# Four of five groups of a down projection in two passes of Strassen's scheme

### What is the reference?

```python
def conv_ffn(hn, w_up, w_fconv, w_down, prefix):
    up = hn @ w_up                                   # 2048 -> 2 * 5504
    up_c, state = causal_dwconv(up, prefix, w_fconv)
    g, u = jnp.split(up_c, 2, axis=-1)
    return (jax.nn.silu(g) * u) @ w_down, state      # 5504 -> 2048

    ffn, ffn_st = conv_ffn(rms_norm(x, norm_ffn), w_up, w_fconv, w_down, ffn_prefix)
    x = x + ffn
...
y_prompt = rms_norm(xp, final_norm)
```

### What does the change do?

The first group of eight chunks stays as plain matmuls. The groups 1 and 2, and then 3 and 4, are each taken as one matrix of 16 chunks, in eight rounds of two output tiles through Strassen's scheme. The rounds use the up projection's ring, its banks and one set of raw quarters (w_raw). A quarter is loaded in two pieces of 256 KB. The seven operands of the activations are loaded in halves of the tokens from the stored chunks, and summed and split beside the first group for the first pass, except T3 and B22; those of the second pass are loaded and built around the turn from the first pass to the second (`first` and `ends`). Two results of each round are added to x_t.

```diff
-DOWN = [(0, 1), (2,), (3, 4)]
-DOWN_AT = [4, 5, 0, 2, 1, 3, 4, 5, 0, 2]
+DOWN = [(0,)]
+PAIRED = [(1, 2), (3, 4)]
+QP = KD // 2
+QS = len(PAIRED) * QP
+QN = JF + QS
+DOWN_AT = {0: 4, 1: 5}
+BLOCKS = list(DOWN_AT)
+FREE_AT = 6
+S_ORDER = [[P_B11, P_NT1, P_NT2, P_T4, P_B21, P_T3, P_B22], [P_B11, P_NT1, P_NT2, P_B21, P_T3, P_B22, P_T4]]
+S_AT = [{P_B11: 0, P_B21: 1, P_NT1: 2, P_T4: 3, P_T3: 4, P_B22: 5, P_NT2: FREE_AT},
+        {P_B11: 0, P_T4: 1, P_NT1: 2, P_B22: 3, P_B21: 4, P_T3: 5, P_NT2: FREE_AT}]
+S_SEEN = [{P_B11: 32, P_B21: 32, P_NT1: 64, P_T4: 32, P_T3: 80, P_B22: 48, P_NT2: 32},
+          {P_B11: 64, P_T4: 64, P_NT1: 128, P_B22: 64, P_B21: 112, P_T3: 112, P_NT2: 64}]
+S_SUMS = [P_NT1, P_NT2, P_T4, P_T3]
+SUM_0, HI_0, LO_0 = KH, 2 * KH, 2 * KH
...
         def part_landed(q, r):
+            if q >= JF:
+                return 16 * (LANDED[r] + (JF + 1) // 2 + KD // RING + 2 * (q - JF + 1))
             return 16 * (q // 2 + 1 + (0 if q % 2 else LANDED[r]))
 
         def raw_set(q):
-            return w_raw if q % 2 == 0 else raw_far
+            return w_raw if q % 2 == 0 or q >= JF else raw_far
...
+            def down_quarter(q, r):
+
+                p, o = divmod(q - JF, QP)
+                m = 2 * o + (r in (R_A21, R_A22))
+                half_k = slice(0, 4 * P) if r in (R_A11, R_A21) else slice(4 * P, 8 * P)
+                for n, g in enumerate(PAIRED[p]):
+                    d = sp.dma_start(w_raw[:, r, 4 * P * n:4 * P * n + 4 * P], wall[U_FFN + g * FU + 4 * GRP + m][:, half_k])
+                    d.then_inc(landed[r], 16)
+
+            def operand_rows(p, i, place, k_half, n):
+
+                for u, g in enumerate(PAIRED[p]):
+                    c = GRP * g + 4 * k_half
+                    sp.dma_start(s_raw[S_AT[p][i]][:, place, 4 * u:4 * u + 4, :],
+                                 hidden_d[c:c + 4, :, n * TH:(n + 1) * TH].rearrange("c p t -> p c t")).then_inc(s_arrived(p, i), 16)
...
+            for d in range(RING, KD):
                 sp.wait_ge(lo_ready, U_FFN + d - RING + 1)
                 down_unit(d)
-                if d == 4 * RING:
+                if d == 5:
+                    operand_rows(0, P_NT1, 1, 0, 0)
+                    operand_rows(0, P_NT1, 0, 0, 1)
+                if d == 6:
+                    operand_rows(0, P_B11, 1, 0, 0)
+                if d == 7:
                     keep_hidden(JF - 1)
-                if d == len(DOWN[0]) * KD + RING:
-                    sp.wait_ge(half_used, 2 * (U_FFN + len(DOWN[0]) * KD))
-                    for b in range(6, 10):
-                        hidden_block(b)
+                    operand_rows(0, P_T4, 1, 1, 0)
+                    operand_rows(0, P_B21, 1, 1, 0)
+                if d == 8:
                     sp.wait_ge(stored, 48)
                     sp.wait_ge(h_out, 32 * JF)
-                    sp.dma_start(lh_in[:, :, :], hidden_d[NG * GRP:JF].rearrange("c p t -> p c t")).then_inc(hb_last, 16)
+                    operand_rows(0, P_NT2, 1, 1, 1)
+
+            for q in range(JF, QN):
+                last = NPROD * (q - 1)
+                turn = q == JF + QP
+                if q == JF:
+                    sp.wait_ge(lo_ready, U_FFN + KD - RING + R_A11 + 1)
+                else:
+                    if turn:
+                        sp.wait_ge(product, last + P_B11 + 1)
+                        operand_rows(1, P_B11, 1, 0, 0)
+                    sp.wait_ge(part_lo, last + P_NT2 + 1)
+                    sp.wait_ge(sum4, q)
+                down_quarter(q, R_A11)
+                if turn:
+                    sp.wait_ge(product, last + P_NT1 + 1)
+                    operand_rows(1, P_NT1, 1, 0, 0)
+                    operand_rows(1, P_NT1, 0, 0, 1)
+                    sp.wait_ge(product, last + P_NT2 + 1)
+                    operand_rows(1, P_NT2, 1, 1, 1)
+                if q == JF:
+                    sp.wait_ge(lo_ready, U_FFN + KD - RING + R_A21 + 1)
+                else:
+                    sp.wait_ge(part_lo, last + P_T3 + 1)
+                down_quarter(q, R_A21)
+                if turn:
+                    sp.wait_ge(product, last + P_B21 + 1)
+                    operand_rows(1, P_T4, 1, 1, 0)
+                if q > JF:
+                    sp.wait_ge(part_lo, last + P_B22 + 1)
+                    down_quarter(q, R_A12)
+                    if turn:
+                        sp.wait_ge(product, last + P_T3 + 1)
+                        operand_rows(1, P_B21, 1, 1, 0)
+                    sp.wait_ge(part_lo, last + P_T4 + 1)
+                    down_quarter(q, R_A22)
+                    if turn:
+                        sp.wait_ge(product, last + P_B22 + 1)
+                        operand_rows(1, P_T3, 1, 1, 1)
+                        operand_rows(1, P_T3, 0, 0, 1)
+                        sp.wait_ge(product, last + P_T4 + 1)
+                        operand_rows(1, P_B22, 1, 1, 1)
+                else:
+                    sp.wait_ge(lo_ready, U_FFN + KD)
+                    down_quarter(q, R_A22)
+                    down_quarter(q, R_A12)
+                    sp.wait_ge(half_used, 2 * (U_FFN + KD) - 1)
+                    operand_rows(0, P_T3, 1, 1, 1)
+                    operand_rows(0, P_T3, 0, 0, 1)
+                    sp.wait_ge(half_used, 2 * (U_FFN + KD))
+                    operand_rows(0, P_B22, 1, 1, 1)
+
+            end = NPROD * (QN - 1)
+            sp.wait_ge(part_lo, end + P_NT2 + 1)
+            sp.wait_ge(sum4, QN)
+            down_unit(KD)
+            sp.wait_ge(part_lo, end + P_T3 + 1)
+            down_unit(KD + 1)
+            sp.wait_ge(product, end + P_NT2 + 1)
+            sp.dma_start(lh_in[:, :, :], hidden_d[NG * GRP:JF].rearrange("c p t -> p c t")).then_inc(hb_last, 16)
+            sp.wait_ge(part_lo, end + P_T4 + 1)
+            down_unit(KD + 2)
+            down_unit(KD + 3)
+            for d in range(KD + RING, N_DOWN + LDN_UNITS):
+                sp.wait_ge(lo_ready, U_FFN + d - RING + 1)
+                down_unit(d)
...
             def down_split(d):
 
                 s = d % RING
-                act.wait_ge(landed[s], 16 * (LANDED[s] + (JF + 1) // 2 + d // RING + 1))
+                act.wait_ge(landed[s], 16 * (LANDED[s] + (JF + 1) // 2 + d // RING + 1 + (2 * QS if d >= KD else 0)))
                 if d >= N_DOWN + RING:
-                    act.wait_ge(half_used, 2 * (U_FFN + (len(DOWN[0]) + len(DOWN[1])) * KD))
+                    act.wait_ge(product, NPROD * QN)
+                elif KD <= d < KD + 3:
+                    act.wait_ge(product, last_part(d % RING) + 1)
+                elif d == KD + 3:
+                    act.wait_ge(evacuated, E_PAIR + 2 * QS)
...
+            def operand_hi(p, i):
+
+                act.wait_ge(s_arrived(p, i), S_SEEN[p][i])
+                if i in S_SUMS:
+                    act.wait_ge(pair_sums, sum_turn(p, i))
+                t, raw = s_part[S_AT[p][i]], s_raw[S_AT[p][i]]
+                nc.scalar.activation(t[:, 0, :, :], raw[:, 1, :, :], ACT.Copy).then_inc(pair_hi, 1)
...
+            part_split(NPROD * JF)
+            part_split(NPROD * JF + 1)
+            for q in range(JF, QN):
+                n = NPROD * q + 1
+                first, ends = q - JF == QP, q - JF == QP - 1
+                if q > JF:
+                    take_c21(q - 1)
+                part_split(n + 1)
+                snap_1(q)
+                if first:
+                    operand_hi(1, P_B21)
+                part_split(n + 2)
+                snap_5(q)
+                if q == JF:
+                    operand_hi(0, P_T3)
+                if first:
+                    operand_hi(1, P_T3)
+                part_split(n + 3)
+                snap_6(q)
+                if q == JF:
+                    operand_hi(0, P_B22)
+                if first:
+                    operand_hi(1, P_B22)
+                part_split(n + 4)
+                if first:
+                    operand_hi(1, P_T4)
+                if ends:
+                    operand_hi(1, P_B11)
+                part_split(n + 5)
+                if ends:
+                    operand_hi(1, P_NT1)
+                if q + 1 < QN:
+                    part_split(n + 6)
+                    part_split(n + 7)
+                if ends:
+                    operand_hi(1, P_NT2)
+            act.wait_ge(hb_last, 80)
+            nc.scalar.activation(lh_hi[:, :, :], lh_in[:, :, :], ACT.Copy).then_inc(h_hi_done, 1)
+            down_split(KD)
+            take_c21(QN - 1)
+            down_split(KD + 1)
+            down_split(KD + 2)
+            down_split(KD + 3)
...
                 n = NPROD * q + i
                 s = part_slot(n)
-                t = part_of(i)
+                p = (q - JF) // QP
+                t = part_of(i) if q < JF else s_part[S_AT[p][i]]
                 out = bank_of(q, bank)
+                if q >= JF and (q - JF) % QP == 0:
+                    pe.wait_ge(pair_hi, HI_0 + s_turn(p, i))
```

(224 more changed lines are left out.)

2 lines of the change are left out of this document (1 added, 1 removed).

### What did one profiled run look like?

One profiled execution on the slowest core, in us unless ns is written; L12 is line 12 of the kernel. 1 busy time (PEld: TensorE's weight loads), 2 busy tenths in 40 slices (PEclk: granted clock), 3 DMA queues, 4 the chain that ended last, 5 costly groups with the idle time before them and its releaser, 6 DMA issues. The chain is left out here.

```text
span 2402.2 us, 44666 instructions
## 1 busy us (share of the span) xinstructions
PE 2366.3 (99%) x18833; PEld 2343.8 (98%) x18833; DVE 1469.6 (61%) x1864; ACT 931.7 (39%) x1491; POOL 316.5 (13%) x321
## 2 busy tenths in 40 slices
PE   9999999999999999999999999999999999999997
PEld 8999999999999998999999999999999999999997
DVE  6823645545622558888888888888888522332226
ACT  7422222222322346455555555555555311222114
POOL 0010101010111001221222222122222000000004
PEclk9999999999999999999999999999999999999999
DMA  7332334232622223534333343333335522422222
GB/s 291 105 120 88 88 103 124 84 118 83 233 88 88 89 106 118 157 120 120 112 110 107 112 120 120 120 111 109 107 113 188 204 93 89 173 88 89 88 88 93
DMA packets 88963, 285.61 MB, mean 119 GB/s; under 512 B 15705, under 2 KB 20137, under 8 KB 86465
## 3 DMA queue, kind: packets, MB, share of 16 engines
q1 hardware_dynamic: 82224, 248.12, 32.2%
q0 software_dynamic: 6400, 34.62, 4.0%
q10 hardware_dynamic: 144, 0.05, 0.0%
HBM read 257.23 MB, written 25.52 MB: 118 GB/s over the span
## 5 line engine op out<-in xcount | busy, mean ns | idle before, releaser
L1735 PE MATMUL ps_out<-parts,w_hi 128*128 128x272 f32 x2448 | 463.2, 289 | 3.6 <-ACT c_gate L1181 2.0
L1789 PE MATMUL ps_out<-d_part,w_hi 128*128 128x272 f32 x2560 | 427.3, 290 | 8.1 <-DVE x_t L2524 3.2
L1381 PE MATMUL ps_out<-a_hi,w_hi 128*128 128x272 f32 x1952 | 407.2, 290 | 0.9 <-DVE w_lo L1845 0.9
L1381 PE MATMUL ps_out<-a_lo,w_hi 128*128 128x272 f32 x1952 | 404.8, 289 | 0.0
L1381 PE MATMUL ps_out<-a_hi,w_lo 128*128 128x272 f32 x1952 | 404.5, 289 | 0.0
L1735 PEld LDWEIGHTS ps_out<-parts,w_hi 128*128 128x128 f32 x2448 | 383.5, 188 | 4.5 <-ACT c_gate L1181 2.6
L1789 PEld LDWEIGHTS ps_out<-d_part,w_hi 128*128 128x128 f32 x2560 | 362.3, 189 | 8.7 <-issue 5.3
L1735 PE MATMUL ps_out<-parts,w_lo 128*128 128x272 f32 x1224 | 353.5, 289 | 0.0
L1735 PE MATMUL ps_a<-parts,w_hi 128*128 128x272 f32 x1680 | 318.6, 289 | 1.6 <-ACT w_hi L1153 1.6
L1381 PEld LDWEIGHTS ps_out<-a_hi,w_hi 128*128 128x128 f32 x1952 | 306.1, 188 | 5.0 <-issue 4.1
L1381 PEld LDWEIGHTS ps_out<-a_hi,w_lo 128*128 128x128 f32 x1952 | 306.4, 188 | 0.0
(11 more groups left out here) (432 smaller groups left out, 3451.6 us busy)
## 6 DMA issues: line engine op xcount, KB each, us to landing
w_raw<-in_wall SPq DMA_DIRECT2D x322, 512.0 KB, 4.3
raw_far<-in_wall SPq DMA_DIRECT2D x84, 512.0 KB, 4.5
hidden<-cv SPq DMA_DIRECT2D x43, 256.0 KB, 4.3
d_in<-hidden SPq DMA_DIRECT2D x10, 1088.0 KB, 12.2
x_t<-in_x SPq DMA_DIRECT2D x4, 1088.0 KB, 9.3
x_t<-in_x POOLq DMA_DIRECT2D x4, 1088.0 KB, 9.8
x_mid<-x_t POOLq DMA_DIRECT2D x4, 1088.0 KB, 5.4
x_t<-x_mid POOLq DMA_DIRECT2D x4, 1088.0 KB, 10.0
```

The lines of the kernel that those rows point to most:

```text
L1381: ins_ = nc.tensor.matmul(out_bank(o, k)[:, 0:n[1]][:, ::-1], w, a[:, c, m:m + n[1]][:, ::-1], start=first and t == 0, stop=last and t == 2)
L1735: mm = nc.tensor.matmul(out[:, ::-1], w, t[:, a, k, :][:, ::-1], start=fresh and k == 0 and j == 0, stop=k == KH - 1 and j == 2, skip_grou ...
L1789: mm = nc.tensor.matmul(down_view(j)[:, k, :][:, ::-1], w, half(h[:, a, :], k)[:, ::-1], start=d == units[0] and b == 0 and t == 0, stop=d ...
```

### How fast was the old version?

| what | before |
|---|---|
| time, median of 3 runs | 2402.59 us (2401.83 to 2405.44) |
| the profiled execution | 2403.8 us, span 2402.2 us |
| TensorE busy | 2366.3 us (99%), 18833 matmuls |
| VectorE busy | 1469.6 us (61%) |
| ScalarE busy | 931.7 us (39%) |
| GpSimd busy | 316.5 us (13%) |
| TensorE clock granted | 0.995 of full |
| DMA | 285.61 MB, mean 119 GB/s |

### Faster or slower?

The edit cost 0.69% of the run time.

| what | before | after |
|---|---|---|
| time, median of 4 runs | 2402.21 us | 2419.07 us (2417.44 to 2419.87) |
| ratio to before | | 1.0069, 95% interval 1.0057 to 1.0081 |
| span of the profiled execution | 2402.2 us | 2417.9 us |
| TensorE busy, matmuls | 2366.3 us (99%), 18833 | 2337.8 us (97%), 18449 |
| VectorE busy | 1469.6 us (61%) | 1653.8 us (68%) |

The 384 matmuls are gone, and the kernel is 16.9 us slower. The changed part starts at the same time in both traces (1859 us). The busy times by stretch, which answer to the earlier trace rows, show where TensorE now stands still: a little in every stretch of paired rounds, and for 25 of the 60 us from 2140 to 2200 us, at the turn from the first pass to the second.

The account below looks back on a forecast made before the run. TensorE was taken to bound the kernel where the change acts; about 52 us gained against 71 added made it about 20 us slower, forecast at 2422 us, range 2396 to 2444 us, with chance 0.75 of slower.

Parts of the forecast that it names:

- a pause removed: Between groups of the down projection: the before's pause of 3.2 us and a little clock go, part of about 52 us gained.
- The gain: Down projection, four of five groups: 2688 matmuls instead of 3072, so 384 fall away, 48 us at 124.7 ns.
- The turn: Between the passes: seven operands, eleven VectorE operations, about 30 us against some 4.6 us free per round; about 22 us lost.
- The rounds: Paired rounds: w_raw's refill delays the second product's weights, 2 to 3 us in each of about 14, some 35 us.
- the load: A22's fetch into w_raw in each round, after the split for T4: takes about 4.3 us.
- the forecast's own steps: From T3's start to the second product's split: A22's load, additions, splits and a join, some 14.5 us against TensorE's 12.
- The forecast's strongest case for a faster kernel: Loads land in 3 us, VectorE catches up; rounds lose 0.5 us, the turn 12: about 2378 us; chance of faster 0.17.
- the entry: Start of the first pass: T3's and B22's operands are loaded only when the plain group ends, about 7 us lost.
- The part behind the paired rounds: Hand-over to the last three chunks, whose first weights wait for the last product: about 3 us lost.
- The clock: TensorE: a lower granted clock after pauses, about 4 us lost.

### Why the forecast of slower held, and which terms were off

The forecast said that TensorE bounds the kernel, that the 384 matmuls saved and a pause removed would give back 52 us, and that new waits on TensorE's path would cost about 71, so that 2422 us would come out. The kernel went from 2402.21 to 2419.07 us. **The main cause is what the paired passes need besides TensorE: the turn between the two passes costs about 35 us, and the single set of raw weight quarters about 1.5 us in each of 14 other rounds, some 21 us; together more than the matmuls saved.** With the second pass multiplying the first pass's operands again (no turn) the kernel took 2388.2 us; with the last quarter to be fetched, A22, loaded only once 2385.4 us; with both 2359.1 us, 42.5 under the kernel before.

In what follows a round is one pair of output tiles; its products run in the order B11, NT1, NT2, B21, T3, B22, T4, and A11 to A22 are its four quarters of weights. Rounds are measured in the trace from the addition on VectorE that takes up B21's result, called the join, to the same one of the next round.

**The gain was sized right.** A round takes 21.0 us where nothing waits (with both left out, 15 rounds in 315 us without a pause of TensorE), against 192 plain matmuls of 124.7 ns, 23.9 us, before: 2.9 us in each of 16 rounds, 47 us for 48 forecast.

**The turn was forecast at 22 us and cost 35.6** (56.6 us between two joins, instead of 21.0). The step that failed is that it was priced by VectorE's work alone. VectorE's share came out at 23.5 us: eleven more operations of 2.42 us go through its queue, nine of them between the round's first addition of weights and the join, in front of the splits that TensorE waits for; and with the operands' loads left out 23.5 us of loss remained, with the same 36.9 us from that addition to the join (16.6 in an ordinary round). With the sums and splits left out as well the kernel took 19.1 us less again (2388.2 us). What the forecast left out is the wait before that. Ten megabytes of operands go through the same queue as the next round's weights; the DMA engines were full at about 370 GB/s for some 27 us, and A22, which stands behind most of the operands, was issued 6.5 us after its place was free, took 7.5 us to land, and let VectorE idle for 12.1 us. Without the loads the kernel took 2407.3 us, 11.8 less.

The Trainium skill, DMA: Bandwidth & Descriptors, Specifications, gives a limit of about 358 GB/s from HBM for a core and 435 GB/s for the fabric. The trace lies between them, with 364 to 388 GB/s in full slices, so for the turn's loads the first of the two is no limit here.

That the forecast's 22 us lies so near VectorE's share is partly luck. Twice a row of 1.34 us was taken for one operation on 2176 columns, 30 us for eleven, and less the 4.6 us free in a round that is 25 us, not 22. One operation took 2.42 us, and eleven of those less 4.6 are 22. The Trainium skill, VectorE: DVE Perf Modes, "The TRN2 errata — SBUF-src ops pay a fixed extra latency per instruction", gives (N + 151) / 0.96 ns for a float32 addition of two tensors, an estimate of 2424 ns here; the trace agrees, with a median of 2419 ns.

**The rounds were forecast to lose 2 to 3 us each, 35 in all, and lost 1.5, 21 in all.** The mechanism was right: A22 can be fetched only when T4's weights, which lie in its place, are split, and three additions and two splits of weights stand between its landing and the second product of the next round. With A22 kept, all other work the same, rounds took 21.03 us instead of 22.5. The term that was mis-sized is the load: 4.3 us was taken from rows of 512 KB; two pieces of 256 KB, landing in 2.9 us each, let the addition start 3.3 us after the split. So in the ordinary round from 2047.5 us on the second product's weights were ready 13.0 us after T3's start against TensorE's 12, and not 14.5; the forecast's own steps add up to about 14.1. The forecast's strongest case for a faster kernel had the loads land in 3 us and the rounds then lose only 0.5 us: the loads did land so soon, and the rounds lost 1.5. It was put at 2378 us, while its terms (7 us for the rounds, 12 for the turn, the others as they stand) give about 2384.

**The ends.** At the entry 7 us were forecast for the last two operands of the first pass, T3's and B22's, which are loaded late. TensorE waited 6.2 us in three places there: 4.4 for T3's weights, which stand on VectorE behind T3's operand, and 1.8 for the first round's NT1 and NT2. The paired stage as a whole (402.3 us for 2688 matmuls of 125 ns, 336 us) leaves 66.3 - 21 - 35.6 = 9.7 us for entry and clock; the granted clock was 0.87 from 1960 to 1980 us. The part behind the paired rounds grew by 4.2 us, 2.6 of it the wait for the first weights of the last three chunks. Both are read from the trace; no run took them away.

**The clock** was priced at 4 us. At the turn TensorE fell to the lower of its two levels, 1.2 GHz, for part of the time (granted 0.73 and 0.68 of 2.4 GHz), after idling up to 14.6 us. There VectorE's queue sets the pace: from the first addition to the join it took 36.9 us in every run that had the turn's sums and splits. What the clock costs by itself was not separated.

The terms nearly add up: 47 us of matmuls and about 5 of the old pause and its clock gained; 35.6 + 21 + 9.7 + 4.2 = 70.5 lost, about 18.5 us slower by the sum and 16.9 measured. The two traces differ by 15.7 us; in them the plain group ahead of the passes ran about 2 us faster than before, which is in no term. The turn was forecast 14 us too low and the rounds 14 too high, so that the total came out closer than its terms is luck.

### What carries over to other kernels?

When a scheme saves work on the engine that bounds, list what each round must fetch before it can start, and when the buffer for it comes free; here one quarter that is freed last, with three additions and two splits in line behind it, gave back 21 of 47 us saved. Where all operands are swapped at once, price three things, each against its own free time: the bytes against the full rate of the DMA engines, what else waits in that queue, and the operations in the order of the queue that must prepare them. A load and a queue behind it add up when the one gates the other, as the 12 us of waiting for a load and the 23.5 us of VectorE's queue did here.

### What did the runs show of the hardware that was not expected?

While the DMA engines were full, issuing a load took longer too, and the weights behind in the queue were held up by it. In ordinary rounds one issue takes 0.33 us on the queue (the median of 32); from 2138 us on, at the turn, six issues of weights took 0.45 to 2.60 us and ten of operands 0.44 to 1.92 us, 1.1 and 1.4 in the median. That the full engines are the reason was not tested. The rows (start, time for all, line, count):

```profile
2141.59 3.43 SPq L683 DMA_DIRECT2D w_raw<-in_wall  x2
2145.07 2.32 SPq L690 DMA_DIRECT2D s_raw<-hidden  x2
2147.44 2.01 SPq L683 DMA_DIRECT2D w_raw<-in_wall  x2
2149.49 8.90 SPq L690 DMA_DIRECT2D s_raw<-hidden  x6
```

A22, the weight quarter that the next round's first addition needs, is the third row: its place was free at 2140.91 us, it is issued from 2147.44 us on, and the addition starts at 2156.73. Operand rows of 1088 bytes, with some weights between them, still moved at about 370 GB/s.
